# mLSTM's decay maxima: spread over the partitions by a trip through memory in place of TensorE products, and four weight buffers in one projection

## The edit

The row of maxima is written to memory (two transfers of four rows of 1 KB) and read back broadcast to all 128 partitions (8 rows x 1 KB for each, 1 MB in all), once for each mLSTM, both issued on ScalarE's queue. For each unit VectorE adds the mask to both 128-column halves; ScalarE's exponentials read SBUF, and one of them becomes two. The ten TensorE product records of each unit and the building of `pick` are gone. In the opening the branch weights have four buffers; the other two stages keep two.

```diff
@@ Mlstm.tensor
-            if s == 0:
-                if u == 0:
-                    pe.wait_ge(self.maxed, 1)
-                else:
-                    pe.wait_ge(self.exped, self.pieces * u)
-                pick, ng = x.pick[32 * dr:32 * dr + ML_H, h, :], x.ng[32 * dr:32 * dr + ML_H, :]
-                bank = m.ps[:, self.DB, :]
-                nc.tensor.matmul(bank[:, P:P + T], pick, ng, start=True, stop=True)
-                for o, at in ((0, 0), (1, P + T)):
-                    nc.tensor.matmul(bank[:, at:at + P], pick, ng[:, o * P:(o + 1) * P], start=True, stop=False)
-                    ins = nc.tensor.matmul(bank[:, at:at + P], ident, m.sq[:, neg[1 - dr], :], start=False, stop=True)
-                ins.then_inc(self.decayed, 1)
@@ Mlstm.scalar
+        if i == 9:
+            act.wait_ge(self.maxed, 1)
+            for dr in range(2):
+                act.dma_start(self.ng_away[ML_H * dr:ML_H * dr + ML_H, :], x.ng[32 * dr:32 * dr + ML_H, :]
+                              ).then_inc(self.ng_stored, 16)
+        if i == 11:
+            act.wait_ge(self.ng_stored, 32)
+            act.dma_start(x.bc, self.ng_away.unsqueeze(0).to_broadcast([P, 2 * ML_H, T])).then_inc(self.ng_in, 16)
...
-                w, four = x.w[:, u % 2, :], m.ps[:, self.DB, :].rearrange("p (a n) -> p a n", a=4)
+                w, free, masked = x.w[:, u % 2, :], x.bc[:, ML_H * dr + h, :], x.masked[:, u % 2, :, :]
...
-                    nc.scalar.activation(w[:, j * T:(j + 1) * T], m.ps[:, self.DB, P:P + T], ACT.Exp, bias=decay(j)
-                                         ).then_inc(self.exped, 1)
-                nc.scalar.activation(w[:, past * T:(past + 1) * T].rearrange("p (a n) -> p a n", a=2), four[:, dr::2, :],
-                                     ACT.Exp, bias=decay(past + dr)).then_inc(self.exped, 1)
-                nc.scalar.activation(w[:, (past + 1) * T:(past + 1) * T + P], four[:, 3 * (1 - dr), :], ACT.Exp,
+                    nc.scalar.activation(w[:, j * T:(j + 1) * T], free, ACT.Exp, bias=decay(j)).then_inc(self.exped, 1)
+                own = w[:, past * T:(past + 1) * T].rearrange("p (a n) -> p a n", a=2)
+                nc.scalar.activation(own[:, dr, :], masked[:, dr, :], ACT.Exp, bias=decay(past + dr))
+                nc.scalar.activation(own[:, 1 - dr, :], free[:, (1 - dr) * P:(2 - dr) * P], ACT.Exp, bias=decay(past + dr)
+                                     ).then_inc(self.exped, 1)
+                nc.scalar.activation(w[:, (past + 1) * T:(past + 1) * T + P], masked[:, 1 - dr, :], ACT.Exp,
                                      bias=decay(past + 1 - dr)).then_inc(self.exped, 1)
@@ Mlstm.vector
+            if s == 0:
+                if u == 0:
+                    dve.wait_ge(self.ng_in, 16)
+                if u >= 2:
+                    dve.wait_ge(self.exped, self.pieces * (u - 1))
+                nc.vector.tensor_tensor(x.masked[:, u % 2, :, :],
+                                        x.bc[:, ML_H * dr + h, :].rearrange("p (o n) -> p o n", o=2),
+                                        m.sq[:, (C_NEG_F, C_NEG_B)[1 - dr], :].unsqueeze(1).to_broadcast([P, 2, P]), ALU.add
+                                        ).then_inc(self.decayed, 1)
@@ Branches
     def load(self, sp, c):
-        if c >= 2:
-            sp.wait_ge(self.y_mult, 4 * (c - 1))
+        if c >= self.deep:
+            sp.wait_ge(self.y_mult, 4 * (c - self.deep + 1))
...
-            self.load(sp, 0)
-            self.load(sp, 1)
-        if i % 4 == 0 and i >= 4 and i // 4 + 1 < 2 * N_BRANCH:
-            self.load(sp, i // 4 + 1)
+            for c in range(self.deep):
+                self.load(sp, c)
+        if i % 4 == 0 and i >= 4 and i // 4 + self.deep - 1 < 2 * N_BRANCH:
+            self.load(sp, i // 4 + self.deep - 1)
@@ opening
-        branch = Branches(nc, sems, m, d["w_branch"][l], f, cut(arena, MODR, 2, 2, 512), cut(arena, X + LSTM, KD, T),
+        branch = Branches(nc, sems, m, d["w_branch"][l], f, cut(arena, MODR, 4, 2, 512), cut(arena, X + LSTM, KD, T),
```

More of the change, by code:

```diff
@@ L1035, in __init__ @@
         (self.f_steps, self.rows_mult, self.rows_out, self.maxed, self.turned, self.cols_out, self.decayed, self.exped,
-         self.scored, self.weighed, self.summed, self.h_done, self.y_steps) = sems(
+         self.scored, self.weighed, self.summed, self.h_done, self.y_steps, self.ng_stored, self.ng_in) = sems(
              "f_steps", "rows_mult", "rows_out", "maxed", "turned", "cols_out", "decayed", "exped", "scored", "weighed",
-             "summed", "h_done", "y_steps")
+             "summed", "h_done", "y_steps", "ng_stored", "ng_in")
+        NUMBER[1] += 1
+        self.ng_away = nc.dram_tensor(f"ng_away{NUMBER[1]}", (2 * ML_H, T), F32, kind="Internal").ap()
         self.ABS, self.EXP, self.EXP1, self.LN, self.LOG_F, self.NEG_F = range(1, 7)
@@ L1053, in tensor @@
         ident, ones = m.sq[:, C_ID, :], m.sq[:, C_ONES, :]
-        tri, strict, neg = (C_TRI_F, C_TRI_B), (C_STR_F, C_STR_B), (C_NEG_F, C_NEG_B)
+        tri, strict = (C_TRI_F, C_TRI_B), (C_STR_F, C_STR_B)
         past = self.past
@@ L1205, in vector @@
             own.step(nc.vector.tensor_scalar(x.lf, gate, 0.0, None, ALU.min))
[L1206 to L1209, removed]
             own.step(nc.vector.memset(x.wide, 0.0))
@@ L1694, in __init__ @@
         self.after, self.ready = after, ready
-        self.y_mult, self.prod_done, self.acc_done, *self.ins = sems("y_mult", "prod_done", "acc_done", "b_in0", "b_in1")
+        self.deep = wb.shape[1]
+        self.y_mult, self.prod_done, self.acc_done, *self.ins = sems(
+            "y_mult", "prod_done", "acc_done", *[f"b_in{j}" for j in range(self.deep)])
         self.gates = None
     def load(self, sp, c):
-        if c >= 2:
-            sp.wait_ge(self.y_mult, 4 * (c - 1))
+        if c >= self.deep:
+            sp.wait_ge(self.y_mult, 4 * (c - self.deep + 1))
         i, half = self.steps[4 * c][0], c % 2
-        sp.dma_start(self.wb[:, c % 2, :, :], self.w[i].rearrange("(a p) n -> p a n", p=P)[
-            :, :, half * 512:(half + 1) * 512]).then_inc(self.ins[c % 2], 16)
+        sp.dma_start(self.wb[:, c % self.deep, :, :], self.w[i].rearrange("(a p) n -> p a n", p=P)[
+            :, :, half * 512:(half + 1) * 512]).then_inc(self.ins[c % self.deep], 16)
     def sync(self, sp, i):
@@ L1728, in tensor @@
         if n % 4 == 0:
-            pe.wait_ge(self.ins[n // 4 % 2], 16 * (n // 8 + 1))
+            pe.wait_ge(self.ins[n // 4 % self.deep], 16 * (n // (4 * self.deep) + 1))
         if n >= 2 or (n and self.single):
@@ L1732, in tensor @@
         for a in range(2):
-            ins = nc.tensor.matmul(m.ps[:, self.bank(n), 0:T], self.wb[:, n // 4 % 2, a, (k % 4) * P:(k % 4 + 1) * P],
+            ins = nc.tensor.matmul(m.ps[:, self.bank(n), 0:T], self.wb[:, n // 4 % self.deep, a, (k % 4) * P:(k % 4 + 1) * P],
                                    self.f.yT[:, i, a, :], start=(a == 0), stop=(a == 1))
@@ L2414, in attention_memory, with mlstm_memory @@
     return x
-def mlstm_memory(arena, at, nblk):
+def mlstm_memory(arena, at, nblk, far, masked):
     x = Mem()
+    x.bc, x.masked = cut(arena, far, 2 * ML_H, T), cut(arena, masked, 2, 2, P)
     wide = nblk * T - P
-    x.pick, x.rows, x.ng, x.prow = (cut(arena, at, ML_H, P), cut(arena, at + 512, 512), cut(arena, at + 1024, T),
-                                    cut(arena, at + 1280, T + 1))
+    x.rows, x.ng, x.prow = cut(arena, at + 512, 512), cut(arena, at + 1024, T), cut(arena, at + 1280, T + 1)
     x.og, x.hh = cut(arena, at + 1540, 2, ML_W), cut(arena, at + 2052, 2, ML_W)
@@ L2483, in opening @@
                      heads.done + rest1.done)
-        lstm = Mlstm(nc, sems, m, vec, f, kv, 1, mlstm_memory(arena, X, NB), (2, 3, 4, 5), attn.done + conv.done)
-        branch = Branches(nc, sems, m, d["w_branch"][l], f, cut(arena, MODR, 2, 2, 512), cut(arena, X + LSTM, KD, T),
+        lstm = Mlstm(nc, sems, m, vec, f, kv, 1, mlstm_memory(arena, X, NB, X + LSTM + 2560, X + LSTM + 4608), (2, 3, 4, 5), attn.done + conv.done)
+        branch = Branches(nc, sems, m, d["w_branch"][l], f, cut(arena, MODR, 4, 2, 512), cut(arena, X + LSTM, KD, T),
                           cut(arena, X + LSTM + 2048, 2, T), (6, 7), attn.done + conv.done,
@@ L2524, in closing @@
         attn = Attention(nc, sems, m, f, kv, 1, attention_memory(arena, X), (1, 2, 3), heads.done)
-        lstm = Mlstm(nc, sems, m, vec, f, kv, 1, mlstm_memory(arena, L, NB), (4, 5, 6, 7), proj.done)
+        lstm = Mlstm(nc, sems, m, vec, f, kv, 1, mlstm_memory(arena, L, NB, 0, 6656), (4, 5, 6, 7), proj.done)
         branch = Branches(nc, sems, m, d["w_branch"][l], f, cut(arena, WB, 2, 2, 512), cut(arena, ACC, KD, T),
@@ L2589, in experts_beside @@
         attn = Attention(nc, sems, m, f, kv, 0, attention_memory(arena, Z), (3, 4, 5), heads.done)
-        lstm = Mlstm(nc, sems, m, vec, f, kv, 0, mlstm_memory(arena, Z, 2), (3, 4, 4, 5), attn.done)
```

(1 more changed line is left out.)

## What the kernel has to compute

```python
def step(carry, inp):                      # mLSTM, one chunk
    ...
    dmat = jnp.where(lower, b[..., :, None] - b[..., None, :] + ih[..., None, :], -jnp.inf)
    inter = b + m[..., None]
    m_t = jnp.maximum(inter, jnp.max(dmat, axis=-1))
    w_intra = jnp.exp(dmat - m_t[..., None])
    w_state = jnp.exp(inter - m_t)
    a = w_intra * jnp.einsum('bthd,bshd->bhts', qc, kc)
    ...

def merge_branches(ys, gate_logits, w_branch, w_out):
    ...
    acc = jax.nn.sigmoid(gl[:, :, 0]) * (ys[0] @ w_branch[0])
    for i in range(1, N_BRANCH):
        acc = acc + jax.nn.sigmoid(gl[:, :, i]) * (ys[i] @ w_branch[i])
    return acc @ w_out
```

## The kernel as it stood

| what | value |
|---|---|
| median of 3 runs | 3182.55 us |
| profiled execution: its own time / its span | 3192.21 us / 3189.8 us |
| PE, DVE, ACT, POOL busy over the span | 71%, 55%, 22%, 48% |
| opening's unit loop, 440 to 500 us: PE busy, DMA share | 20.00 of 20 us in each third, 1.01 to 1.03 |
| opening, 520 to 540 us: PE busy, DMA share | 11.02 of 20 us, 1.02 |
| opening, 540 to 560 us: DMA share | 0.48 |
| closing, 2350 to 2380 us: PE busy, PE clock, DMA share | 30.00 of 30 us, 0.77, 0.00 |
| opening: row of maxima ready on DVE / first of the products that spread it on PE | 433.8 us / 439.93 us |
| closing: row of maxima ready on DVE / first of the products that spread it on PE | 2289.2 us / 2297.98 us |

### Profiler output for the unedited kernel

One profiled execution on the slowest core, in us unless ns is written; L12 is line 12 of the kernel. 1 busy time (PEld: TensorE's weight loads), 2 busy tenths in 40 slices (PEclk: granted clock), 3 DMA queues, 4 the chain that ended last, 5 costly groups with the idle time before them and its releaser, 6 DMA issues. The chain is left out here.

```text
span 3189.8 us, 32179 instructions
## 1 busy us (share of the span) xinstructions
PE 2275.2 (71%) x10877; PEld 1359.1 (43%) x10877; DVE 1746.8 (55%) x4736; ACT 685.8 (22%) x1324; POOL 1539.3 (48%) x1650
## 2 busy tenths in 40 slices
PE   4999998787867888666886687555898555444444
PEld 2776676663434665322553355221576422111001
DVE  1202334466776566676556755672234766666662
ACT  2225432224211221212112221111341111101000
POOL 0001221156565555666556655674000477777774
PEclk8999999997767997767998788765789766555556
DMA  7678998599999999999999999997202999999997
GB/s 280 210 271 279 344 357 299 182 392 404 340 386 377 410 408 362 396 391 392 400 411 402 400 412 411 404 396 289 97 7 95 363 407 408 408 405 403 406 400 306
DMA packets 351290, 1093.23 MB, mean 343 GB/s; under 512 B 33010, under 2 KB 105738, under 8 KB 343194
## 3 DMA queue, kind: packets, MB, share of 16 engines
q0 software_dynamic: 248960, 912.04, 73.7%
q1 hardware_dynamic: 102122, 179.15, 15.6%
q10 hardware_dynamic: 48, 0.01, 0.0%
HBM read 1083.73 MB, written 72.02 MB: 362 GB/s over the span
## 5 line engine op out<-in xcount | busy, mean ns | idle before, releaser
L2212 DVE CUSTOM_DVE_ANT_0 expert_rows<-expert_rows,ps 128x1024 f32<-128x1024 f32 x768 | 933.4, 1218 | 578.7 <-DMA expert_rows<-in_peer_u,chosen 561.1
L2109 PE MATMUL ps<-expert_rows,weights 128*32 128x512 f32 x3072 | 590.6, 849 | 676.1 <-DMA expert_rows<-in_peer_v,row_of 672.7
L1973 POOL DMA_INDIRECT expert_rows<-in_peer_u,chosen x768 | 726.5, 946 | 648.9 <-DVE chosen L2320 384.7
L1986 POOL DMA_INDIRECT expert_rows<-in_peer_v,row_of x768 | 727.1, 947 | 528.3 <-PE ps L2109 359.9
L2109 PEld LDWEIGHTS ps<-expert_rows,weights 128*32 128x32 f32 x3072 | 77.3, 125 | 955.8 <-issue 940.9
L1622 PE MATMUL ps<-front,arena 128*128 128x256 f32 x1536 | 371.6, 397 | 17.3 <-DMA arena<-flat 12.1
L1622 PEld LDWEIGHTS ps<-front,arena 128*128 128x128 f32 x1536 | 300.8, 200 | 98.3 <-issue 45.6
L2037 PE MATMUL ps<-h,wq 128*128 128x256 f32 x768 | 203.8, 420 | 12.5 <-ACT subkeysT L2127 12.5
L660 PE MATMUL ps<-front,arena 128*128 128x256 f32 (+1 forms) x816 | 194.4, 395 | 17.9 <-DMA arena<-flat 14.4
L2037 PEld LDWEIGHTS ps<-h,wq 128*128 128x128 f32 x768 | 155.6, 209 | 70.6 <-issue 29.9
L660 PEld LDWEIGHTS ps<-front,arena 128*128 128x128 f32 (+1 forms) x816 | 153.8, 192 | 62.2 <-issue 27.5
(11 more groups left out here) (362 smaller groups left out, 3141.8 us busy)
## 6 DMA issues: line engine op xcount, KB each, us to landing
arena<-flat SPq DMA_DIRECT2D x52, 1024.0 KB, 8.1
flat<-in_w_in POOLq DMA_DIRECT2D x48, 1024.0 KB, 10.2
arena<-in_ada_w POOLq DMA_DIRECT2D x40, 1024.0 KB, 6.2
arena<-in_w_in SPq DMA_DIRECT2D x31, 1024.0 KB, 5.4
wq<-flat_q SPq DMA_DIRECT2D x32, 512.0 KB, 7.0
expert_rows<-in_peer_u,chosen POOLq DMA_INDIRECT x768, 8.2
expert_rows<-in_peer_v,row_of POOLq DMA_INDIRECT x768, 8.0
ada_w<-in_ada_w SPq DMA_DIRECT2D x4, 2048.0 KB, 23.4
```

The costliest lines, as they stand in the source:

```text
L1973: nc.gpsimd.indirect_dma_start(x.ring[:, j % self.R, :], None, self.u_rows, bass.IndirectOffsetOnAxis(x.chosen[:, w, q:q + 1], 0)).then_in ...
L1986: nc.gpsimd.indirect_dma_start(x.ring[:, j % self.R, :], None, self.v_rows, bass.IndirectOffsetOnAxis(x.rows[:, w % 4, 4 * c + r:4 * c + r ...
L2109: ins = nc.tensor.matmul(m.ps[to:to + 32, half, :], flat[:, r * P + 32 * c:r * P + 32 * c + 32], x.ring[:, self.place_of["v", a] % self.R, ...
L2212: nc.vector.tensor_tensor_reduce(u, u, rows, 1.0, 0.0, ALU.mult, ALU.add, x.dots[:, at:at + 1]).then_inc(self.u_dotted, 1)
```

## A guess before measuring

TensorE was taken to bound the opening and closing, and gathers on full DMA engines the expert stage. The terms, 20 + 8 - 6 = 22 us gained, gave 3161 us, 8 in 10 between 3143 and 3179.

## Measured

New time over old: 0.9903, so faster.

The changed kernel took 3156.34 us in the median (3150.67 to 3170.10, six runs) against 3188.59 us for the kernel before beside it: a ratio of 0.9903, 95% interval [0.9886, 0.992], some 31 us (26 to 36). The profiled execution after has a span of 3159.0 us, 30.8 us less than that of before.

The account below looks back on a forecast made before the run.

Parts of the forecast that it names:

- Closing, 8 us forecast: Closing: about 17 us of products leave a full TensorE while DMA is idle; 8 us of gain counted.
- The discount for other waits: Closing: VectorE's and ScalarE's fixed order beside attention exposes other waits, so 8 us counted of about 17 us.
- Opening, 20 us forecast: Opening: removed TensorE products and earlier branch weight loads, less a round-trip stall, give 20 us.
- the cap: Opening: the copies to flat layout run to about 548 us and limit the gain, taken as 20 us.
- 17 us for products: Opening: removed products are 20.3 us of TensorE records, counted as 17 us because records overlap, all on the path.
- 9 us for branch weights: Opening: two more buffers start loads well over 10.0 us earlier, returning 9 us of TensorE's 11.4 us wait.
- A stall of 5 us of TensorE for the round trip: Opening: storing and reading back the maxima stalls VectorE and, behind its branch products, TensorE some 5 us.
- Expert stage, 6 us lost forecast: Expert stage: one more MB on full DMA engines and VectorE's wait for it hold up gather buffers; 6 us lost.

## Looking back

### Why the prediction was right, and where its terms were wrong

The forecast was 3161 us: gains of 20 us in the opening (layer 1's mLSTM beside gates and branch products) and 8 us in the closing (layer 2's mLSTM beside attention), and a loss of 6 us in the expert stage (a smaller mLSTM beside the gathers of expert rows). The measured median was 3156.34 us beside 3188.59 us for the kernel before. The direction held. That the time came within 5 us is in part luck: all three terms were off and partly made up for each other, and the gain of some 31 us in place of 22 met a kernel before that measured 3188.59 us over six runs where the forecast had started from 3182.55 over three.

The main cause of the outcome is TensorE's time for the removed products in the closing. There the loop over the mLSTM's eight units of head and direction fell from 89.4 to 72.3 us, 17.1 of the 30.8 us between the two traces. With the same products put back in opening and closing as work that nobody reads or waits for, it took 89.6 us, and the kernel was 9 us under before instead of 31. Two other executions of the changed closing, one of a kernel with two weight buffers and one without some of the copies, took 66.0 us for the loop, so it gained 17 to 23 us.

- **Closing, 8 us forecast, 17.1 measured: mis-sized.** The mechanism was right (a full TensorE, idle DMA engines). The discount for other waits that would come up in their place was too large: waits of the attention scores on ScalarE's exponentials rose from 1.4 to 3.7 us in all, the scores of the mLSTM waited 2.1 us for ScalarE, and the row of maxima was back in time. The low clock (0.50, the lower of its two levels, over the loop's first 20 us) made the products dearer, 23.6 us of records against 20.3 in the opening. And with less work the loop spent less time at the lower clock: weighted by the granted clock of its ten-us stretches, an estimate, the loop holds some 72 us of full-clock time before and 60 after, so about 12 of the 17 us are work and 5 are clock.
- **Opening, 20 us forecast, 8.3 measured in the traces: the cap was mis-sized.** The forecast took 17 us for products and 9 us for branch weights, less 5 us for the round trip of the maxima, and capped the sum where GpSimd's copies of later weights end. But every weight load of this stage shares the DMA engines with these copies (a DMA share of 1.01 and more from 420 to 540 us). The 11.4 us of waiting for branch weights vanished and 7.0 us more for gate weights and 10.9 us for output weights appeared. Neither part alone moved the end of the opening (587.8 us before, 590.1 in another execution of the same opening): products removed with two buffers 589.0, four buffers alone 587.2. Both together brought 579.5. Without 27 of the copies, one execution each, the change gave 13.4 us there, and its unit loop alone 16.8, the 17 us forecast for the products.
- **A stall of 5 us of TensorE for the round trip: 0.9 us measured.** The trip took 14.5 us, longer than the forecast's 12 (the store, put at 4 us from no row, took 5.4 to the issue of the read; the read, put at 8.1, took 9.1), and VectorE idled 13.23 us; TensorE was itself 6.41 us late at that point, waiting for gate weights, and had gate products and scores to do.
- **Expert stage, 6 us lost forecast, 4.8 us gained [0.3, 9.3] measured with the mLSTM's change there alone: the step failed.** The step said that the gathers fill the DMA engines, that TensorE's products are worth nothing there and that VectorE, waiting for the extra transfer, holds the gathers up. That the gathers fill the DMA engines is true of most of the stage (a DMA share of 1.00 from 960 to 1500 us) and wrong in the mLSTM's unit loop, where the products did cost: TensorE was full at a clock of 0.50, the DMA share had fallen to 0.84 and 0.72, and GpSimd waited 24.3 us for TensorE before it could issue gathers; with the change there alone it waited 12.8. That VectorE holds the gathers up came true: GpSimd's wait for VectorE's dot products rose from 8.9 to 18.4 us. The two nearly cancel, and the gain, hardly more than nothing at the low end of its interval, does not show in that run's profiled execution (1710.0 us from the opening's end to the closing, 1709.8 before). What is shown is that the 6 us were not lost.

In the opening's loop of the kernel before, 425 to 513 us, GpSimd's queue moved 25.82 MB in 6688 packets, 3.86 KB each, and SyncE's 4.96 MB in 4184 packets, 1.19 KB each. The Trainium skill, DMA: Bandwidth & Descriptors, section on queues, rings and completion order, says that each DMA engine goes round its queues a packet at a time. If its packets are the ones counted here, an estimate from that rule and these sizes gives SyncE about 1.19 of 5.05 parts, 0.24, while both queues have work. The trace shows 4.96 of 30.85 MB, 0.16, over a stretch in which SyncE's queue was not always waiting, so it neither bears the rule out nor contradicts it.

What stays open: what the four buffers and the expert stage are worth in the whole kernel. The traces give the four buffers 9.5 us at the opening's end beside the changed mLSTM, while the medians of two and four buffers lie 3 us apart, inside both intervals; executions of the same expert stage differed by up to 10 us (from the opening's end to the closing's units 1706.8 us with the changed kernel, 1696.9 with two buffers).

### What to carry to other kernels

A stage that is bound by one engine on average can be bound by another for the 50 us in which the changed work runs, as the expert stage was here: read the windows of that stretch, clock included, before booking an engine's work as free. Where the DMA engines are full, a wait taken from one load can move to the next load of the same queue, as 11.4 us for branch weights did here to gate and output weights; the gain of a deeper buffer is read at the stage's end, not from the wait that it removes. To tell an engine's time from a dependency, put the removed work back with nobody waiting for it.

### What the runs showed of the hardware that was not expected

Loads of equal size did not fare alike on full DMA engines: from 425 to 513 us of the changed kernel 1 MB took a median of 24.0 us to land from SyncE's queue (gate weights), 10.2 us from GpSimd's (copies) and 9.1 us from ScalarE's (the broadcast of the maxima). The three differ in queue, in pattern and in what lay ahead of them (two of the gate loads were issued 4.8 and 0.4 us behind a branch load on the same queue); which of these counts was not tried.

TensorE's clock fell to 0.66 in one stretch of the closing's loop of the changed kernel (2337 to 2347 us) and stayed at 1.00 from 2297 us on in the kernel with two buffers, whose closing is the same program: 72.3 against 66.0 us for the loop. The run of the changed kernel without the 27 copies took 66.0 us too, while five executions with the products in the loop, the put-back run among them, took 89.2 to 89.7 us.
